# Own job lists for the opening of a two-stage mixer kernel's second stage

**Profile.** One profiled execution on the slowest core, in us unless ns is written; L12 is line 12 of the kernel. 1 busy time (PEld: TensorE's weight loads), 2 busy tenths in 40 slices (PEclk: granted clock), 3 DMA queues, 4 the chain that ended last, 5 costly groups with the idle time before them and its releaser, 6 DMA issues. The chain is left out here.

```text
span 2370.8 us, 72009 instructions
## 1 busy us (share of the span) xinstructions
PE 2287.6 (96%) x31129; PEld 1721.6 (73%) x31129; DVE 1308.5 (55%) x2477; ACT 1427.8 (60%) x2820; POOL 569.9 (24%) x1070
## 2 busy tenths in 40 slices
PE   6999999999999998889999999999999998999998
PEld 5777777777777766778888887888888874544443
DVE  6444444444444443566777776767777775432222
ACT  8466666666666645546776666666676774543323
POOL 0000000000000001155555554455555555000000
PEclk9999999999999998999999999999999999999999
DMA  7112222222211111123222222222222234354453
GB/s 244 67 55 73 73 73 69 69 81 91 73 54 54 54 63 48 43 52 78 76 71 73 69 67 76 76 76 76 76 67 74 56 93 145 115 167 150 152 160 125
DMA packets 198779, 204.74 MB, mean 86 GB/s; under 512 B 108608, under 2 KB 151936, under 8 KB 194112
## 3 DMA queue, kind: packets, MB, share of 16 engines
q1 hardware_dynamic: 196304, 184.41, 26.3%
q10 hardware_dynamic: 2160, 15.73, 1.8%
HBM read 119.81 MB, written 80.28 MB: 84 GB/s over the span
## 5 line engine op out<-in xcount | busy, mean ns | idle before, releaser
L675 PE MATMUL d<-h,w_hi 128*128 128x256 f16 (+1 forms) x3264 | 527.4, 270 | 9.8 <-DVE w_lo L1133 8.1
L675 PE MATMUL d<-h,w_lo 128*128 128x256 f16 (+1 forms) x1632 | 436.7, 270 | 0.0
L1816 POOL TENSOR_TENSOR r_inv_tmp<-r_inv 64x30 f32<-64x30 f32 (+14 forms) x480 | 259.5, 541 | 435.0 <-DMA r_inv<-scratch_blocks 398.7
L675 PEld LDWEIGHTS d<-h,w_hi 128*128 128x128 f16 x3264 | 315.1, 98 | 55.6 <-issue 14.9
L1855 PE MATMUL r_d<-h,w_hi 128*128 128x256 f16 (+1 forms) x1824 | 297.0, 269 | 0.8 <-DVE carry_s L2394 0.8
L1818 POOL TENSOR_TENSOR r_inv<-r_inv,r_inv_tmp 64x30 f32<-64x30 f32 (+14 forms) x480 | 278.2, 580 | 37.6
L1855 PE MATMUL first<-h,w_hi 128*128 128x256 f16 x1664 | 282.5, 273 | 0.0
L1855 PE MATMUL r_d<-h,w_lo 128*128 128x256 f16 (+1 forms) x912 | 241.6, 269 | 0.0
L1855 PE MATMUL first<-h,w_lo 128*128 128x256 f16 x832 | 227.2, 273 | 0.1
L1759 POOL MEMSET r_run_s<- 128x128 f16 x1 | 0.2, 204 | 930.6 <-POOLq L360 930.6
L1855 PEld LDWEIGHTS r_d<-h,w_hi 128*128 128x128 f16 x1824 | 171.9, 98 | 37.2 <-issue 14.7
(11 more groups left out here) (323 smaller groups left out, 4792.3 us busy)
## 6 DMA issues: line engine op xcount, KB each, us to landing
h<-in_x SPq DMA_DIRECT2D x33, 512.0 KB, 3.8
r_ops<-in_x SPq DMA_DIRECT2D x33, 512.0 KB, 4.2
out_y<-r_ops SPq DMA_DIRECT2D x33, 512.0 KB, 2.9
scratch_hT<-h SPq DMA_DIRECT2D x16, 1024.0 KB, 7.0
h<-scratch_hT ACTq DMA_DIRECT2D x15, 1024.0 KB, 7.0
scratch_mg<-m_hl SPq DMA_DIRECT2D x33, 256.0 KB, 2.0
r_zr<-scratch_zr SPq DMA_DIRECT2D x33, 256.0 KB, 3.6
r_bon<-scratch_bonus SPq DMA_DIRECT2D x33, 256.0 KB, 4.7
```

Of the source, the lines that this page charges most:

```text
L675: mm = pe.matmul(out, lhs(k, a, w), rhs(k, a, w), start=(n == 0), stop=(n == len(terms) - 1))
L1816: step(pool.tensor_tensor(tmp, inv[0:n, 0:u, u:u + 1].to_broadcast([n, u, w]), inv[0:n, u:u + 1, u + 1:32].to_broadcast([n, u, w]), ALU.mult))
```

**Timings so far.**

| what | value |
|---|---|
| time, median of 3 runs (range) | 2369.71 us (2369.08 to 2376.93) |
| span of the profiled execution | 2370.8 us |
| TensorE busy, whole span | 2287.6 us, 96% |
| VectorE, ScalarE, GpSimd busy | 55%, 60%, 24% |
| mean granted clock of TensorE | 0.994 |
| TensorE busy 930 to 960 us, of 30 us | 6.00 + 9.57 + 5.70 us |
| TensorE busy 960 to 1010 us, of 50 us | 10.00 + 8.85 + 10.00 + 8.35 + 6.93 us |
| TensorE busy 1010 to 1070 us, of 60 us | 10.00 + 9.01 + 8.88 + 8.30 + 9.07 + 7.14 us |
| TensorE busy 1070 to 1130 us, of 60 us | 10.00 in each 10 us |
| granted clock 930 to 950 us, 950 to 1130 us | 0.83, 1.00 |
| spacing of matmuls of 128 columns in round x10 of block 0, from 959.3 us | 0.055 us |

**Task.**

```python
xm = p_shift + mu * (prev - p_shift)                 # token shift on projected channels
r, kr, vr, wd, ad = split(xm)
w = exp(-0.606531 * sigmoid(w0 + tanh(wd) @ w_up))   # low-rank decay
a = sigmoid(a0 + ad @ a_up)                          # low-rank rate
kk = normalised(kr * k_k);  kr = kr * (1 + (a - 1) * k_a)
S_t = S_{t-1} (diag(w_t) - kk_t^T (a_t * kk_t)) + v_t^T k_t ;   y_t = S_t r_t
```

**Patch.** The opening gets lists of its own, one for each engine, with the block written behind each job. TensorE's order in block 0 and block 1 changes (x6 ahead of the low-rank products; x10 of block 0 ahead of its block products; scores, inner and turn of the first chunk between the last rounds of block 1, its block products behind them), and so do ScalarE's and VectorE's. The first chunk's steps move from separate calls into the lists. The bodies are as they were.

```diff
+PE_OPEN = """
+    x12@0*3 x4@0*6 x6@0*6 lwa0@0 lwa2@0 x0@0*6 kn@0 x2@0*6 x8@0*6 x10@0*6 xs@0 x12@1*3 bs@0
+    x4@1*6 x6@1*6 lwa0@1 lwa2@1 x0@1*6 kn@1 x2@1*6 x8@1*6 scores@0 x10@1*6 inner@0 turn@0 xs@1 solve@0 join@0
+""".split()
+ACT_OPEN = """
+    taken:x12@0 tanh_w@0 taken:x4@0 taken:x6@0 tanh:lw0@0 tanh:la0@0 tanh:lw2@0 tanh:la2@0 squares:0@0 squares:2@0
+    k_factor@0 taken:x0@0 gamma@0 rnorm:0@0 rnorm:1@0 taken:x2@0 taken:x8@0 taken:x10@0 load_h@0
+    taken:x12@1 tanh_w@1 taken:x4@1 taken:x6@1 tanh:lw0@1 tanh:la0@1 tanh:lw2@1 tanh:la2@1 squares:0@1 squares:2@1
+    k_factor@1 taken:x0@1 gamma@1 rnorm:0@1 rnorm:1@1 taken:x2@1 taken:x8@1 turned@0 z1@0 join_e@0
+""".split()
+DVE_OPEN = """
+    mixed:x12@0 mixed:x4@0 mixed:x6@0 decay@0 clamp:0@0 mixed:x0@0 clamp:1@0 unit:0@0 unit:1@0 k_prime@0 mixed:x2@0
+    beta@0 a@0 mixed:x8@0 mixed:x10@0 strict:0@0 strict:1@0 rkk@0 kappa@0 r@0 mixed:x12@1 bonus:0@0 bonus:1@0
+    mixed:x4@1 mixed:x6@1 decay@1 clamp:0@1 mixed:x0@1 clamp:1@1 unit:0@1 unit:1@1 k_prime@1 mixed:x2@1
+    beta@1 a@1 mixed:x8@1 masked@0 td@0 strict:0@1 strict:1@1 rkk@1 kappa@1 keep_w@0 join_o@0
+""".split()
+POOL_OPEN = "invert@0".split()
+SP_OPEN = "blocks_out@0 blocks_in@0 bonus_out@0 inverse_back@0 blocks_out@1 blocks_in@1".split()
 def opening_jobs(table):
-    for b, back in ((0, False), (0, True), (1, False)):
-        for token in table:
-            if (token[0] == "-") == back:
-                token, _, n = token.lstrip("-").partition("*")
-                name, _, arg = token.partition(":")
-                if name not in STEP + AHEAD + POST + ("out", "td"):
-                    yield from script_jobs(name, arg, b, int(n or 1))
+    for token in table:
+        token, _, n = token.partition("*")
+        token, _, b = token.partition("@")
+        name, _, arg = token.partition(":")
+        if name in AHEAD:
+            yield name, int(b)
+        else:
+            yield from script_jobs(name, arg, int(b), int(n or 1))
...
-            for n, jobs in enumerate(PE_JOBS):
+            for jobs in PE_JOBS:
                 run(jobs, does)
-                if n == 0:
-                    scores(0)
-                    inner(0)
-                    turn(0)
-                    solve_ahead(0)
-                    join_inverse(0)
...
-            for n, jobs in enumerate(side_program(DVE_BODY, does)):
+            for jobs in side_program(DVE_OPEN, DVE_BODY, does):
                 run(jobs, does)
-                if n == 0:
-                    keep_scores(0)
-                    turn_inverse(0)
-                    keep_w(0)
-                    odd_join(0)
```

More of the change, by code:

```diff
@@ L1315, in pe_program @@
     done, count = [], {}
-    for part in [opening_jobs(PE_BODY)] + [body_jobs(PE_BODY, b) for b in range(NB + 1)]:
+    for part in [opening_jobs(PE_OPEN)] + [body_jobs(PE_BODY, b) for b in range(NB + 1)]:
         jobs = []
@@ L1328, in pe_program, with side_program @@
     return done
-def side_program(table, mine):
+def side_program(opening, table, mine):
     todo = [j for j in out_jobs() if j[2] in mine]
     marks = point_units()
-    done = [list(opening_jobs(table))]
+    done = [list(opening_jobs(opening))]
     for b in range(NB + 1):
@@ L1729, in _ @@
             sp.wait_ge(tail_out.sem, tail_out.at(0, 3))
-            for n, jobs in enumerate(side_program(SP_BODY, does)):
+            for n, jobs in enumerate(side_program(SP_OPEN, SP_BODY, does)):
                 run(jobs, does)
@@ L1824, in _ @@
             set_up()
-            for jobs in side_program(POOL_BODY, does):
+            for jobs in side_program(POOL_OPEN, POOL_BODY, does):
                 run(jobs, does)
@@ L2342, in _ @@
                     "join_e": even_join}
-            for n, jobs in enumerate(side_program(ACT_BODY, does)):
+            for jobs in side_program(ACT_OPEN, ACT_BODY, does):
                 run(jobs, does)
-                if n == 0:
-                    keep_turned(0)
-                    keep_z1(0)
-                    even_join(0)
         @block.vector
```

**Estimate beforehand.** TensorE was taken to bound the kernel, with only its idle time at the second stage's start winnable. Terms of 2.7 + 5.9 - 3.6 gave about 5 us at the join, perhaps 1 us kept: 2368.5 us, range 2361 to 2374.

**After the run.** New time over old: 1.0034, so close to no change.

The changed kernel takes 2380.05 us (median of 14 runs, 2375.62 to 2384.31), the kernel before 2370.61 us in the same sessions (14 runs, 2368.63 to 2378.54). The ratio is 1.0034, with a 95% interval of 1.0025 to 1.0043: slower by a third of a per cent, about 8 us. The time lies above the range that was forecast.

A forecast was written before the change was run, and what follows sets the result against it.

The forecast's parts named there:

- What bounds the kernel: TensorE, 96% busy and full past 1070 us, sets the end; only its idle time at the second stage's start can be won.
- A wait filled ahead of a chain that is no shorter comes back: Block 0: x6 fills the 3.6 us low-rank wait, but that time reappears at the block products behind the same ScalarE-VectorE chain.
- A lead of 5 us at the join: First chunk's join: TensorE about 5 us ahead, from 2.7 + 5.9 - 3.6 us; most expected to be lost 50 us later.
- the 5.9 us of waits in block 1: 960 to 1010 us: rounds ahead of the low-rank products and behind the scores cover nearly all of the 5.9 us.
- a new wait at the join: First chunk's join: its releasing copy stands behind two masks and two passes on VectorE, costing some 3.6 us.
- Block 0's term: Block 0: x10's 48 matmuls newly lie before the block products, filling 2.7 us of TensorE's wait.
- An inverse 2 to 4 us later, with 2 us of slack, eats the gain: Block 1's products and GpSimd's inverse come 2 to 4 us later against 2 us slack; TensorE keeps perhaps 1 us.
- The way to slower, 2375 us: Block 1's inverse comes a full 4 us later and the clock falls; about 2375 us, chance of slower 0.05.
- The fall of the clock: Part of the slower case: TensorE's clock falls in the new idle time at block 1's late inverse; no separate size.

The follow-up runs named there:

- block 1 put back: Changed kernel with block 1's products ahead of the first chunk's scores and its low-rank products ahead of its x6 round again; 2367.68 us, ratio 0.9986 to the kernel before.

**Why the prediction was right or wrong.**

The forecast was 2368.5 us (2361 to 2374), no change within 0.5%. Measured were 2380.05 us against 2370.61 us, ratio 1.0034 (1.0025 to 1.0043). The change stayed within half a per cent, as forecast, but the kernel became slower where a small gain was expected. Times "into the stage" count from GpSimd's first operation of the second stage, in one profiled execution of each kernel.

The main cause of the loss: block 1's products were moved in TensorE's list behind the first chunk's scores, the x10 round, the inner product and the turning, so that GpSimd's inverse of them starts 8.0 us later (80.3 us into the stage, before 72.3), and TensorE waits 7.0 us for it at the inner product of block 1's first chunk, where it had waited 0.9 us. With these products alone put back the kernel took 2371.46 us (ratio 1.0003); with only these products moved in the old order it took 2379.20 us (1.0039); with the inverse itself shortened in the changed kernel it took 2371.14 us (1.0004), while the same shortening before the change gained nothing measurable (1.0002).

- **What bounds the kernel: held.** The forecast said that TensorE's idle time at the second stage's start is all that can be won. The loss is idle time of TensorE too, some 50 us behind the first chunk's join.
- **A wait filled ahead of a chain that is no shorter comes back: held.** The wait of 3.6 us for the low-rank input in block 0 went, but for 2.2 us that are the start of the stage, and that for block 0's products was 3.5 us again, although x10 now ran ahead of it.
- **A lead of 5 us at the join: failed.** It was 0.6 us: the load that ScalarE issues behind the join comes 73.6 us into the stage, before 74.2 us. At block 1's inner product TensorE was 1.3 us behind instead (it came there 123.0 us into the stage, before 121.7). The forecast took 2.7 us from block 0, nearly all of the 5.9 us of waits in block 1, and 3.6 us off for a new wait at the join.
  - Block 0's term was there and was lost again. With x10 and the products of block 0 done TensorE was 3.3 us ahead; then block 1's first round (x12) took 4.4 us in place of 2.6, at a granted clock of 0.50 to 0.66 behind the wait for block 0's products, and at the round after it (x4) the lead was 1.1 us. Before the change the clock was at 0.50 behind the wait for the low-rank input, from 936.6 to about 943 us, and at 1.00 here.
  - Of the 5.9 us only some 2 us went, mainly the 1.6 us for block 1's products, which now stand later. The low-rank products still waited 1.2 us, the inner product 1.7 us, the solve 1.0 us. The inner product waited because the first chunk's transposition stands in VectorE's list behind the chain for block 1's products, whose last operand came 2.0 us later (63.2 us into the stage, before 61.1), with the x6 round ahead of block 1's low-rank products. With the products put back TensorE waited 4.8 us for these operands; with the low-rank products of block 1 put back as well it waited 1.6 us, and the kernel took 2367.68 us (ratio 0.9986, 0.9975 to 0.9997).
  - The new wait at the join was 2.3 us, 1.9 us with only the products moved in the old order, and none with the products put back: it goes with their place.
- **An inverse 2 to 4 us later, with 2 us of slack, eats the gain: right in kind, both sizes wrong.** It came 8.0 us later: the products' store began 6.1 us later, of which their place alone makes 5.1 us by the run in the old order, and the way through DRAM took 10.2 us in place of 8.2. The 2 us of slack were read from the time at which the loads of the finished inverse had been issued (to 1052.6 us); in that execution the last was issued at 1052.2 us and none landed in under 1.8 us, so with the transposition at 1054.7 us the slack was at most 0.7 us. VectorE's transposition of the inverse starts 7.4 us later (125.5 us into the stage, before 118.1), and so does the inner product (130.0 us, before 122.7).
- **The way to slower, 2375 us: the right way, too cheap by 5 us and left outside the range.** As the lead was not there, almost the whole delay fell on TensorE. With the 1 MB load issued later the time was 2375.52 us (ratio 1.0029, 1.0018 to 1.0041); its interval overlaps that of the change and its inverse started no sooner (80.0 us into the stage), so the load's part of the time stays open.
- **The fall of the clock: came, and cost little more than the wait.** In the wait of 7.0 us the granted clock fell to 0.50 and stayed there until near 1075 us. From the start of this inner product to the start of block 3's inverse it was 77.7 to 77.9 us in the four kernels whose clock stayed at 1.00 here (the kernel before, both kernels with the short inverse, the products alone put back). It was 78.9 us with the change, 78.5 us with only the products moved, 78.1 us with the load later, and 79.0 us with block 1 put back, where the clock fell to 0.54 without a long wait. So, in single executions, some 0.2 to 1.3 us go with the fall.

The Trainium skill, "TensorE: Matmul & The Clock Gate", section "What's actually happening", names two states of TensorE's clock, 2.4 and 1.2 GHz; the trace agrees, with 1.00 and 0.50 around the wait. The Trainium skill, "DMA: Bandwidth & Descriptors", section "Queues, rings and completion order", says that the queues of SyncE and ScalarE are rings on the same 16 DMA engines. The blocks' load agrees: it took 5.9 us beside ScalarE's load (with the change, and with the inverse shortened besides) and 3.6 to 3.9 us in the six other kernels, where no such load was under way with it.

**What to carry to other kernels.**

A job that feeds a long detour (here 8 us of transfers and 38 us on another engine before the result comes back) should leave first, even where the engine that issues it must wait for its operands: with block 1's products early TensorE waited 4.8 us for them and the kernel took 2371.46 us, with them late it did not wait there and took 2380.05 us. Before a filler is put ahead of a wait, follow the chain whose end is waited for, and see whether the filler delays that chain itself. Where slack is read from a timeline, count from the landing of a transfer, not from its issue. Where two transfers were never in flight together only by their order in the lists, a reordering can bring them together.

**What the runs showed of the hardware.**

Some of VectorE's operations took longer while GpSimd ran the inverse, and some did not. The same operation in two places of the changed kernel (timeline; the second number is its duration):

```profile
1048.83 0.72 DVE L2574 TENSOR_SCALAR r_ops<-r_bu,r_seg_rows 128x512 f32<-128x512 f32 x1
1049.48 0.76 DVE L2574 TENSOR_SCALAR r_yT<-r_bu,r_seg_rows 128x512 f32<-128x512 f32 x1
```

```profile
1077.16 0.47 DVE L2574 TENSOR_SCALAR r_ops<-r_bu,r_seg_rows 128x512 f32<-128x512 f32 x1
1077.55 0.47 DVE L2574 TENSOR_SCALAR r_yT<-r_bu,r_seg_rows 128x512 f32<-128x512 f32 x1
```

In the first pair GpSimd is in the inverse, in steps of 0.54 to 0.60 us; in the second it is idle. With only the products moved in the old order the operations ran beside steps of 0.57 to 0.63 us and took 0.73 to 0.79 us. In the kernel before they ran beside the end of the inverse and took 0.47 to 0.50 us: steps of 0.30 to 0.35 us, and GpSimd's last operation, which took 0.71 us there, and 0.36 us in the kernel with only the products moved, where VectorE was all but idle beside it. With the short inverse, already over, they took 0.48 us. So beside GpSimd's work either engine's operation can take longer than alone; what decides which is not shown. The Trainium skill, "SBUF — State Buffer", section "Who interferes with whom", says that VectorE in modes that use two ports, which tensor_scalar can enter where its operands allow it, contends with GpSimd. The 0.72 to 0.76 us of the first pair, against 0.47 us, agree with that; no run shows in which mode the operations ran.
